# Norms whose 1/rms comes from logarithm and exponential on ScalarE, with finer steps and with small matmuls moved between stages

**Profile.** The page is one execution under the profiler, slowest core; times in us unless marked ns, Lnnn a source line. Parts: engine busy times, 40 slices in busy tenths (PEclk is TensorE's granted clock), DMA queues, the critical chain, the costliest instruction groups (busy, mean ns, idle before and its releaser), DMA issues.

```text
span 1646.0 us, 29088 instructions
## 1 busy us (share of the span) xinstructions
PE 1495.4 (91%) x11238; PEld 1348.5 (82%) x11238; DVE 1208.4 (73%) x1913; ACT 724.2 (44%) x949; POOL 52.1 (3%) x38
## 2 busy tenths in 40 slices
PE   4597898999989878999978899999999999899998
PEld 1484488999987668999967766889998877899997
DVE  7998647888879956888875545386666769466665
ACT  2222445444454235443444566354545442355443
POOL 2501200000000000000001000000000000000000
PEclk9698999999999989999979899999999999999999
DMA  8334827878845744878822400335554433245551
GB/s 350 128 103 166 298 99 301 316 297 309 325 163 197 275 193 184 347 294 304 301 111 103 128 14 1 130 106 202 178 185 170 164 119 103 77 149 176 182 182 51
DMA packets 55188, 307.85 MB, mean 187 GB/s; under 512 B 6631, under 2 KB 7688, under 8 KB 30984
## 3 DMA queue, kind: packets, MB, share of 16 engines
q1 hardware_dynamic: 53272, 302.40, 49.6%
q10 hardware_dynamic: 1840, 4.41, 0.9%
HBM read 304.17 MB, written 1.05 MB: 185 GB/s over the span
## 4 chain that ended last, share of the span: by engine, by line
PE 83%; DVE 9%; ACT 4%; issue 2%; DMA 2%; POOL 0%; ACTq 0%; DVEq 0%
PE bank L1845 66%; PE bank L1785 2%; PE bank L2192 2%; PE bank L2057 2%; PE bank L2042 2%; PE bank L2158 2%; DVE rstd L1244 2%; DMA arena<-in_mod_later 1%; DVE hf L1262 1%; DVE h_lo L1272 1%; PE bank L1799 1%; PE bank L2176 1%; PE bank L1811 1%; ACT w_hi L650 1%; PE bank L1896 1%
## 5 line engine op out<-in xcount | busy, mean ns | idle before, releaser
L1845 PE MATMUL bank<-h_hi,w_hi 128*128 128x256 f32 x2184 | 639.4, 293 | 64.1 <-DVE h_lo L1272 53.3
L1845 PE MATMUL bank<-h_lo,w_hi 128*128 128x256 f32 x2184 | 627.9, 287 | 0.0
L1845 PE MATMUL bank<-h_hi,w_lo 128*128 128x256 f32 x2184 | 627.4, 287 | 0.0
L1095 DVE TENSOR_TENSOR w_lo<-raw,w_hi 128x2048 fp32r<-128x2048 f32 x186 | 426.5, 2294 | 135.2 <-ACT w_hi L650 134.1
L1845 PEld LDWEIGHTS bank<-h_hi,w_hi 128*128 128x128 f32 x2184 | 428.5, 196 | 79.4 <-issue 65.8
L1845 PEld LDWEIGHTS bank<-h_lo,w_hi 128*128 128x128 f32 x2184 | 429.7, 197 | 1.1 <-issue 0.7
L1845 PEld LDWEIGHTS bank<-h_hi,w_lo 128*128 128x128 f32 x2184 | 428.9, 196 | 0.0
L650 ACT ACTIVATE w_hi<-raw 128x2048 fp32r<-128x2048 f32 x186 | 355.3, 1911 | 163.9 <-PE bank L1845 117.9
L1845 PE MATMUL bank<-a_hi,w_hi 128*128 128x256 f32 (+1 forms) x760 | 222.5, 293 | 9.9 <-DVE a_lo L1272 3.7
L1845 PE MATMUL bank<-a_lo,w_hi 128*128 128x256 f32 (+1 forms) x760 | 220.2, 290 | 0.0
L1845 PE MATMUL bank<-a_hi,w_lo 128*128 128x256 f32 (+1 forms) x760 | 220.0, 290 | 0.0
(11 more groups left out here) (265 smaller groups left out, 1486.6 us busy)
## 6 DMA issues: line engine op xcount, KB each, us to landing
raw<-in_stream SPq DMA_DIRECT2D x186, 1024.0 KB, 4.9
arena<-in_mod_stream SPq DMA_DIRECT2D x64, 768.0 KB, 6.4
arena<-in_mod_later SPq DMA_DIRECT2D x48, 512.0 KB, 6.8
raw<-in_mod_pe SPq DMA_DIRECT2D x36, 512.0 KB, 5.8
arena<-in_mod_pe SPq DMA_DIRECT2D x12, 512.0 KB, 12.6
sq<-in_bias SPq DMA_DIRECT2D x8, 256.0 KB, 7.0
x<-in_x_t ACTq DMA_DIRECT2D x1, 1024.0 KB, 9.2
arena<-in_ctx_t SPq DMA_DIRECT2D x1, 1024.0 KB, 4.9
```

What stands on the lines that cost most here:

```text
L1095: nc.vector.tensor_tensor(w_lo[s][:], raw[s][:], w_hi[s][:].bitcast(F32), ALU.subtract).then_inc(lo_done, 1)
L1845: ins = nc.tensor.matmul(out_, l, r, start=first and n == 0, stop=last and n == 2, **kw)
```

**Old kernel.**

| | before |
|---|---|
| time, median of 3 (lowest to highest) | 1651.62 us (1650.77 to 1657.58) |
| the profiled execution: its own time, its span | 1647.83 us, 1646.0 us |
| mean granted TensorE clock, share of full speed | 0.956 |
| TensorE matmuls, busy | 1495.4 us (91%), 11238 instructions |
| VectorE, busy | 1208.4 us (73%), 1913 instructions |
| ScalarE, busy | 724.2 us (44%), 949 instructions |
| chain that ended last, by engine | PE 83%, DVE 9%, ACT 4%, issue 2%, DMA 2% |
| one turn of the first feed-forward loop (284.15 to 320.67 us) | 36.52 us; VectorE busy 32.28 us of it, ScalarE 15.85 us, DMA share 0.85 |

**Computes.**

```python
def rmsnorm(x, g):
    xf = x.astype(F32)
    y = xf * lax.rsqrt(jnp.mean(xf * xf, axis=-1, keepdims=True) + EPS)
    return (y * g.astype(F32)).astype(x.dtype)

def modulate(h, shift, scale):
    return h * (1.0 + scale[:, None, :]) + shift[:, None, :]
...
    cs = jax.nn.silu(c)
    for layer in range(DEPTH):
        mod = cs @ mod_w[layer] + mod_b[layer]
        sh1, sc1, g1, sh2, sc2, g2 = jnp.split(mod, 6, axis=-1)
        h = modulate(rms_norm(x, norm_g[layer, 0]), sh1, sc1)
...                                    # a mixer: y
        x = x + g1[:, None, :] * y
        h = modulate(rms_norm(x, norm_g[layer, 1]), sh2, sc2)
        x = x + g2[:, None, :] * conv_ffn(h, ffn_w_up[layer], ffn_w_gate[layer],
                                          ffn_dw_w[layer], ffn_dw_b[layer], ffn_w_down[layer])
    return rms_norm(x, final_g)
```

**Patch.** 1/rms is now exp(-0.5 ln(mean + eps)), two operations of ScalarE; the reciprocal of VectorE is gone. The squares of the last pair, the scaling and the high part go tile by tile. Each first projection after a norm works through two output tiles together (a feed-forward part through up to three), in the order in which normalised tiles come, and its banks are opened by a matmul of zeros. All 16 sums of `mod_block` are kept, and `mod_turn` stands mostly ahead of or between norms. `later_w` takes the place of the buffers of `mod_block`, so its loads wait until that is done, and the pieces of `later` are dealt out anew. `stay_awake` issues matmuls of zeros behind the sums of some norms.

```diff
-        LATER = FREE + START_SLOTS * HALF
-        later_w = [at(LATER + i * PM_COLS, PM_COLS) for i in range(LATER_SLOTS)]
+        later_w = [at(i * PM_COLS, PM_COLS) for i in range(LATER_SLOTS)]
+        MOD_KEEP = FREE + START_SLOTS * HALF
+        mod_keep = at(MOD_KEEP, MOD_BLOCKS * MOD_COLS)
...
-            return range((0, 6, 14, 22, 30, 40)[p], (6, 14, 22, 30, 40, 48)[p])
+            return range((0, 0, 9, 18, 29, 40)[p], (0, 9, 18, 29, 40, 48)[p])
...
-                    if m >= LATER_SLOTS:
+                    if m < LATER_SLOTS:
+                        sp.wait_ge(sem("mod_used"), MOD_SLOTS + 2 * MOD_BLOCKS)
+                    else:
...
-                nc.scalar.activation(std[:], bank[7][:, 0:T], ACT.Sqrt, bias=eps[:, 0:1], scale=1.0 / NORMS[n]["width"])\
-                    .then_inc(sem("std_ready"), 1)
+                nc.scalar.activation(std[:], bank[7][:, 0:T], ACT.Ln, bias=eps[:, 0:1], scale=1.0 / NORMS[n]["width"])\
+                    .then_inc(sem("log_ready"), 1)
+                act.wait_ge(sem("log_ready"), n + 1)
+                nc.scalar.activation(rstd[:], std[:], ACT.Exp, scale=-0.5).then_inc(sem("rstd_ready"), 1)
...
-                for p in range(v["kt"] // 2):
-                    act.wait_ge(sem("scaled"), SCALED[n] + p + 1)
-                    for k in range(2 * p, 2 * p + 2):
+                for k in range(v["kt"]):
+                    act.wait_ge(sem("scaled"), 2 * SCALED[n] + k + 1)
...
+                        act.wait_ge(sem("x_half"), X_HALF[n])
+                        square_tile(n, DT - 2)
                         act.wait_ge(sem("x_ready"), ready + p + 1)
+                        square_tile(n, DT - 1)
...
             def norm_rstd(n):
-                dve.wait_ge(sem("std_ready"), n + 1)
-                nc.vector.reciprocal(rstd[:], std[:]).then_inc(sem("rstd_ready"), 1)
                 dve.wait_ge(sem("rstd_ready"), n + 1)
...
+                for k in range(min(3, tiles)):
+                    scaled(k)
+                for k in range(tiles):
+                    lower(k)
+                    if k and k + 2 < tiles:
+                        scaled(k + 2)
...
+            def stay_awake(n):
+
+                for i in range(n):
+                    nc.tensor.matmul(bank[i % 3][:], zeros[:, 0:P], zeros[:], start=True, stop=True)
+
+            def mod_turn(b0, blocks, dst=6):
+
+                for b in blocks:
+                    pe.wait_ge(sem("mod_used"), MOD_SLOTS + 2 * (b0 + b) + 2)
+                    for n in range(3 * b, 3 * b + 3):
+                        ins = nc.tensor.matmul(bank[dst][:, n:n + 1], mod_keep[:, n * P:(n + 1) * P], ones[:, 0:1], start=True, stop=True)
+                    ins.then_inc(sem("mod_turned"), 1)
...
+                if staged is not None:
+                    if late:
+                        pe.wait_ge(staged[0], staged[1][0])
+                    open_banks(fill, tiles // 2)
+                    for j, k in enumerate(order):
+                        if j % 2 == 0:
+                            pe.wait_ge(staged[0], staged[1][j // 2])
+                        for n in range(tiles):
+                            ins = three(half(4 + (fill + n // 2) % 2, n % 2), w_at(q, k, kt, n * P), (hh[:, k, :], hl[:, k, :]),
+                                        False, j == kt - 1, skip_group_check=True)
...
+                stay_awake(13)
                 for b in range(4):
                     nc.tensor.matmul(bank[b][:], zeros[:, 0:P], zeros[:], start=True, stop=False, skip_group_check=True)
...
+                def first_up_gate(q, staged):
...
+                    for p in range(DT // 2):
+                        pe.wait_ge(staged[0], staged[1][p])
+                        pair(0, 0, p)
+                        ins = pair(0, 1, p)
+                        if p == DT // 2 - 1:
+                            ins.then_inc(chunk_done, 1)
+                        pair(1, 0, p)
+                    for p in range(DT // 2):
+                        ins = pair(1, 1, p)
+                    ins.then_inc(chunk_done, 1)
...
                         up_gate(s, q, i)
-                        if b0 is not None and e:
-                            mod_turn(b0 + 1, 9 * i + 3, i, parts=1)
                         down(s - 1, q + 2, i)
-                        if b0 is not None:
-                            mod_turn(b0 + 2 * e, 9 * i + 6 * e, i, parts=1)
+                if f == 0:
+                    mod_turn(b0, range(2, 6))
                 down(10, q0 + 32, last=True)
...
             norm_sum(2)
+            mod_turn(MB[1], (0, 1))
+            mod_turn(MB[1], range(6, 10), 2)
...
+                else:
+                    mod_turn(MB[1], range(10, 16), 2)
...
             norm_sum(LAYER_NORM)
+            stay_awake(20)
             projection("cm_out", 4, h_of(LAYER_NORM))
-            ffn(1, MB[4])
+            ffn(1)
             norm_sum(5)
+            mod_turn(MB[4], range(0, 8))
...
             norm_sum(6)
+            mod_turn(MB[4], range(8, 16))
...
             norm_sum(12)
+            stay_awake(17)
```

More of the change, by code:

```diff
@@ L301, in build @@
         diag = [at(ffn0 + i * P, P) for i in range(2 * PE_TAPS)]
-        LATER = FREE + START_SLOTS * HALF
-        later_w = [at(LATER + i * PM_COLS, PM_COLS) for i in range(LATER_SLOTS)]
-        later_acc = [at(LATER + LATER_SLOTS * PM_COLS + i * T, T) for i in range(2)]
-        both_wide = at(LATER + LATER_SLOTS * PM_COLS + 2 * T, DT, 32)
+        later_w = [at(i * PM_COLS, PM_COLS) for i in range(LATER_SLOTS)]
+        later_acc = [at(LATER_SLOTS * PM_COLS + i * T, T) for i in range(2)]
+        MOD_KEEP = FREE + START_SLOTS * HALF
+        mod_keep = at(MOD_KEEP, MOD_BLOCKS * MOD_COLS)
+        both_wide = at(MOD_KEEP + MOD_BLOCKS * MOD_COLS, DT, 32)
         v_mla = at(0, 2 * KEYS // T, D)
@@ L463, in build @@
         LAYER_NORM, FINAL, FINAL_2 = 3, 5, 14
+        X_HALF = {1: 1, 2: 2, 4: 3, 5: 4, 6: 5, 11: 6, 12: 7, 13: 8, 14: 9}
         FFN_NORM = {0: 1, 1: 4, 2: 11, 3: 13}
@@ L571, in _ @@
             load_ffn(0, MB[1])
+            load_plain("cm_in", 0, 2)
             load_later(0, 6)
-            load_plain("cm_in", 0, 6)
+            load_plain("cm_in", 2, 6)
             load_later(6, 12)
@@ L657, in square, with square_tile @@
             def square(n, p):
-                nc.scalar.activation(tiles_of(sq, p), tiles_of(NORMS[n]["src"], p), ACT.Square).then_inc(sem("sq_ready"), 1)
+                nc.scalar.activation(tiles_of(sq, p), tiles_of(NORMS[n]["src"], p), ACT.Square).then_inc(sem("sq_ready"), 2)
+            def square_tile(n, k):
+                nc.scalar.activation(sq[:, k, :], NORMS[n]["src"][:, k, :], ACT.Square).then_inc(sem("sq_ready"), 1)
             def norm_std(n):
@@ L664, in norm_std @@
                     act.wait_ge(sem("rstd_ready"), n)
-                nc.scalar.activation(std[:], bank[7][:, 0:T], ACT.Sqrt, bias=eps[:, 0:1], scale=1.0 / NORMS[n]["width"])\
-                    .then_inc(sem("std_ready"), 1)
+                nc.scalar.activation(std[:], bank[7][:, 0:T], ACT.Ln, bias=eps[:, 0:1], scale=1.0 / NORMS[n]["width"])\
+                    .then_inc(sem("log_ready"), 1)
+                act.wait_ge(sem("log_ready"), n + 1)
+                nc.scalar.activation(rstd[:], std[:], ACT.Exp, scale=-0.5).then_inc(sem("rstd_ready"), 1)
             def norm_upper(n):
                 v = NORMS[n]
-                for p in range(v["kt"] // 2):
-                    act.wait_ge(sem("scaled"), SCALED[n] + p + 1)
-                    for k in range(2 * p, 2 * p + 2):
[L674 to L678, removed]
+                for k in range(v["kt"]):
+                    act.wait_ge(sem("scaled"), 2 * SCALED[n] + k + 1)
+                    if v["l"] is None:
+                        ins = nc.scalar.activation(v["parts"][0][:, k, :], hf[:, k, :], ACT.Copy)
+                    else:
+                        ins = nc.scalar.activation(v["parts"][0][:, k, :], hf[:, k, :], ACT.Identity,
+                                                   bias=mod[:, v["l"], v["sh"] + k:v["sh"] + k + 1])
                     ins.then_inc(sem("upper_ready"), 1)
@@ L683, in norm_x @@
                 for p in range(DT // 2):
-                    if ready is not None:
+                    if ready is not None and p == DT // 2 - 1:
+                        act.wait_ge(sem("x_half"), X_HALF[n])
+                        square_tile(n, DT - 2)
                         act.wait_ge(sem("x_ready"), ready + p + 1)
-                    square(n, p)
+                        square_tile(n, DT - 1)
+                    else:
+                        if ready is not None:
+                            act.wait_ge(sem("x_ready"), ready + p + 1)
+                        square(n, p)
                 norm_std(n)
@@ L695, in projection_norm @@
                         hi_upto(Q[name] + c + 3)
+                    if c == 3:
+                        act.wait_ge(sem("x_half"), X_HALF[n])
```

(117 more changed lines are left out.)

**Effect.** The kernel now needs 1.5% more time.

The changed kernel took 1677.22 us (median of 4; before 1651.19 beside it), a ratio of 1.015 with a 95% interval of 1.0121 to 1.0178: 26 us (1.5%) slower. The profiled execution took 1676.26 us, its span is 1674.4 us.

What follows compares the result with a forecast made beforehand. TensorE was taken to set the time, with 83% of the chain matmuls. Gains of 14 + 13 + 6 less 2 and 2 made 29 us, so about 1622; it predicted 1621 us, 1601 to 1637 in 8 of 10 cases.

Steps and rivals of the forecast that it cites:

- about 2 us for the later pieces, whose first six leave a gap: Ahead of the convolution mixer: six pieces move into the mixer and leave a gap, costing about 2 us.
- Turns, 14 us: Feed-forward loops: one-column matmuls stretch a turn from 34.6 to 36.5 us; moving them into gaps gains 14 us.
- First projections, about 1.6 us at ten places: Behind norms: 96 matmuls near full pace, about 1.6 us at ten places, less some 3 for convolution cover: 13 us.
- Single tiles, 0.6 us a norm: From the scaling's start to the first product, 2.9 us: about 0.6 goes at eleven norms, 6 us gained.
- Logarithm and exponential, nothing gained: In the norms: Ln and Exp each load a table, nothing gained; some 2 us lost where Sqrt had stayed loaded.
- The rival of one shared table: In the norms: Ln and Exp share one table, 15 times 1.28 us less, 1603 us; chance 0.2.
- the 2 us charged for extra loads: At norms where Sqrt's table had stayed loaded: the table loads of Ln and Exp lose some 2 us.
- The strongest way to slower: Norms and feed-forward turns: both table loads open everywhere, VectorE with late weights takes back the turns: about 1661 us; slower 0.04.

**Why the prediction was wrong.**

1621 us was forecast (1601 to 1637), with a chance of 0.90 for faster. 1677.2 us was measured, 1.5% slower than before, with an interval of 1.2 to 1.8%.

**The step that failed** is the charge of "about 2 us for the later pieces, whose first six leave a gap". The `later` pieces are the blocks of `in_mod_later` that TensorE sums for a fourth layer; the change moved six of them out of the gap ahead of the convolution mixer. The prediction gave no row for the 2 us, and never set the new deal of the pieces against the order in which one queue issues the loads. The convolution mixer grew from 132.1 to 196.5 us, 64.5 us, and that is the cause of the slower kernel. The six pieces that TensorE used to work through ahead of the mixer now wait for its second round. The next pieces need the buffers that those six hold, and the weight chunks 6 and 7 of the mixer's first projection (cm_in) and the first ones of its last (cm_out) are issued behind these next pieces in the one queue. So the chunks leave late (cm_in 6 at 41.3 instead of 12.4 us into the mixer). TensorE in turn stands at the first piece of a group for a copy that ScalarE makes only after splitting the late chunk: 49.4 us of waiting where there were 3.0.

Three runs show it. The new deal alone, in the kernel before, made the mixer 189.3 us and the kernel 1708.5 us. The old deal put back in the changed kernel made the mixer 131.2 us and the kernel 1614.7 us. The new deal kept and the loads reordered gave 148.0 us and 1626.0 us, so some 48 of the 64.5 us are the order, and 16 us stay with the deal itself. With the old deal put back the kernel lies inside the forecast range, so this one term carries the miss.

**The rest of the sum** was 31 us of gain (14 for the turns, 13 for the first projections, 6 for single tiles, less 2 for tables). Outside the mixer the kernel gained 36.1 us. No run put one of these steps back by itself, other than the logarithm and exponential, so their sizes are read from the traces.

- *Turns, 14 us.* These are the one-column matmuls of `mod_turn`, taken out of the feed-forward loops. The mechanism was right: the loops of the first two feed-forward parts run at the pace of the third, 1392 matmuls in 167.3 us. These two parts became 10.1 and 8.6 us shorter, first projection included, and the two norms that took the turns over 2.3 us longer. Of that, 24 chunks of each part took 146.1 us before and 138.5 at the new pace: 15.2 us for both parts, 12.9 less the 2.3. At the end of the parts nothing was gained: in the first, the last four chunks (23 us of matmuls at 0.120 us) took 28.4 us to the next norm's sums, against 28.2 before, with VectorE's low parts and `mod_block` on the chain.
- *First projections, about 1.6 us at ten places.* The first 96 matmuls behind a norm were to run at full pace, as more of them go with each normalised tile. It held where zeros kept TensorE busy: 96 matmuls of cm_out went from 13.78 to 11.77 us, of hy_in (the first projection of the long convolution) from 14.40 to 12.07. It did not at cm_in, 13.77 and 13.85 us, where the granted clock was 0.52 and 0.50 at first (below), nor behind a norm in the latent attention, 13.28 and 13.18 us, at 0.61 and 0.62 over the first 4.4 and 4.3 us. The third feed-forward part gave back what it gained: the first convolution then held TensorE for 1.7 us, as forecast, and mla_out (the projection ahead of it), that part and its norm took 235.6 us against 236.0.
- *Single tiles, 0.6 us a norm.* The scaling and the high part go tile by tile. Ahead of the third feed-forward part, the one norm read for this, the time from scaling to first product is 2.12 us (1109.15 to 1111.27) against 2.88: 0.76 gained.
- *Logarithm and exponential, nothing gained.* Right for a norm where only this chain runs: each function loads its table, 30 loads in 15 norms, and from the first function to the scaling pass 2.32 us against 2.36. (0.47 + 1.28 + 0.47 us, which the prediction set equal to 2.36, is 2.22; with the gaps between the steps the new way took 2.32.) The rival of one shared table did not come true. The Trainium skill, "ScalarE: Activation LUTs", section "Table sets: the hidden batching unit", has a set that holds both functions. In this kernel the trace shows a load ahead of each, 15 and 15, and the measurement decides. With Sqrt and reciprocal put back in the kernel with the reordered loads, the kernel was not faster but 7.6 us slower in the medians (ranges overlapping), so the 2 us charged for extra loads were not seen.

The chain's lines of the 96 matmuls, cm_in and cm_out, first in the kernel before, then after:

```profile
467.46 13.77 PE bank L1845 x96
599.51 13.78 PE bank L1845 x96
...
452.08 13.85 PE bank L1872 x96
648.58 11.77 PE bank L1872 x96
```

The strongest way to slower that the prediction named (both table loads open at every norm, and VectorE with late weights taking back the gain of the turns, 1661 us) was not the one that came. It named late weights, but as a cost in the feed-forward loops, and these kept their gain; the late weights of the mixer stood behind a buffer wait in the queue.

**What to carry to other kernels.**

When work that frees buffers is moved, read the queue that issues the loads from top to bottom, and ask of each transfer behind a buffer wait who frees that buffer and what must land first: one wait there holds all that stands behind it, whatever its own buffer. The loads should stand in the order in which the compute engines will free and need them, and a new deal of work is only half a change without its load order. And before a reciprocal is traded for two functions, count the table loads: at 1.28 us each, one more on the chain, with 0.42 us for the second function, eats a reciprocal of 1.76 us.

**What the runs showed of the hardware that was not expected.**

A TensorE kept busy with one-column matmuls still fell to the lower clock. Windows of the kernel after at the convolution mixer's norm and first projection, then at cm_out, where 20 matmuls of zeros with 512 columns filled the gap (stretch, then busy time and count of each engine, granted clock, DMA share, GB/s):

```profile
443.50:448.00 4.50, 4.50 (x26) 4.08 (x26) 1.55 (x4) 3.90 (x7) 0.00 (x0) 1.00 0.97 376
448.00:452.10 4.10, 4.10 (x29) 4.10 (x30) 2.89 (x9) 2.79 (x6) 0.00 (x0) 0.73 1.05 431
452.10:456.00 3.90, 3.90 (x18) 3.81 (x19) 3.72 (x10) 2.77 (x6) 0.00 (x0) 0.50 1.01 420
456.00:460.00 4.00, 4.00 (x32) 4.00 (x32) 2.79 (x3) 1.53 (x1) 0.00 (x0) 0.91 0.67 279
...
648.60:652.00 3.40, 3.40 (x28) 3.40 (x29) 3.21 (x8) 1.62 (x4) 0.00 (x0) 1.00 0.02 5
```

The first column of busy time says that TensorE was never idle from 443.5 us on. Yet the clock left 2.4 GHz (1.00) while it ran turns of one column (0.73 over that stretch) and was 1.2 GHz (0.50) over the first 3.9 us of products, and the first 96 products took 13.85 us. Behind wide matmuls of zeros it stayed at 1.00, and 96 products took 11.77 us. In the kernel before, with nothing in the gap at cm_out, the same stretch ran at 0.50:

```profile
599.50:603.00 3.50, 3.49 (x16) 3.50 (x17) 3.15 (x8) 1.07 (x3) 0.00 (x0) 0.50 0.02 5
```

The two gaps differ in more than the kind of matmul, and no run changed that alone, so that the narrow matmuls are what let the clock fall is not shown.
